# A two-layer hybrid decoder: the attention's meta block last, HGRN's key update ahead of a weight half, and a quarter of the weight halves on GpSimd

## The chip, the cores and the metric

One Trainium2 chip, one core of it. The metric is the device time of one launch in microseconds. Times of three runs are given, and one further execution was taken with the hardware profiler. The engines are called as in the profile: PE is TensorE, DVE is VectorE, ACT is ScalarE, POOL is GpSimd, SP is SyncE.

## The reference

Two layers over 16 meta tokens and 512 real ones (528 columns here), width 2048, all in float32. Each layer is `h <- h + W_out(concat(mixers * silu(gate)))`, and the mixers read one projection `rms_norm(h) @ W_in`:

```python
xn = rms_norm(h, norm_g)
proj = xn @ w_in
oa = hgrn2_mixer(qa, fa, ia, lb, valid)              # 4 heads, gated linear recurrence
qh = rope(rms_norm(qb...), pos); kh = rope(rms_norm(kb...), pos)
yb = swa_sink_attention(qh, kh, vh, sinks)           # 16 heads, window 128, meta keys always visible
yc = multiscale_pool(uc, valid, pool_w, pool_scale)  # causal windows of 2, 4, 8, 16
mixed = concat([ya * silu(ga), yb * silu(gb), yc * silu(gc)])
return h + mixed @ w_out
```

## The kernel before, in words

**Slots and ticks.** Everything is transposed: channels on the 128 partitions, tokens along the free axis. The weight matrices are cut into chunks of 128 output channels, and each chunk is one *slot*, numbered N over both layers and n within a layer (58 slots a layer: 42 of the input projection, 16 of the output projection). A slot has 16 *ticks*, one for each 128-row piece of the contraction. In each tick TensorE makes the three products hi*hi, hi*lo and lo*hi of the float32 operands split into a rounded high part and the rest (`w_hi`, `w_lo`, `x_hi`, `x_lo`), into `ps_gemm`. All other work is laid into these ticks by hand: each engine's program is a loop over slots and ticks with conditions that say what goes there. So each engine has a fixed order, and semaphores alone keep them in step.

**The weight halves.** In slot N, ScalarE rounds the next slot's weights into `w_hi` in four quarters at ticks 2, 5, 8 and 11 (`HI_TICKS`). One tick later another engine subtracts, `w_lo = w_stage - w_hi`, a quarter at a time (`w_low`). That is VectorE (L1213), except for the chunks in `WLO_POOL` (slots 12 to 20 of each layer), which GpSimd does (L544). TensorE waits for a quarter at every fourth tick, on the semaphore of the engine that made it. `lows_before` counts the quarters of each.

**The attention** is done in batches `q` of four heads of one 128-token block `b` (block 0 is the 16 meta tokens). `att_batches` lists them in the order in which they run: in layer 0 blocks 0 to 4, in layer 1 blocks 1 to 4, four batches a block. It starts at slot 11. Each batch has four *cells*, and `CELL_TICKS` says how many ticks a cell of a block lasts (in layer 0: 1.0, 1.6, 1.95, 1.95, 1.95). Behind the last batch the cells last 1.2 ticks. Each step of a batch stands so many cells behind its score product (`..._LAG`):

- `scores` (L947): PE, keys against the queries `a_q_stack`; then L1427, DVE: scale, mask and maximum (`a_p`, `att_stat`); then ACT's exponential (L808)
- `sink_minus_max` (L587), POOL; it waits for all four maxima of the batch
- `probs_meta` (L556, L558), POOL: the part of the probabilities that belongs to the meta keys, as a high and a low part (`a_pmeta`)
- `probs_t` (L961), PE transposes; ACT (L824) and DVE (L1459) split them in `a_pt_hi` and `a_pt_lo`
- `probs_meta_t` (L974), PE: transposes what L558 wrote; DVE spreads it (L1440)
- `values` (L989, L993), PE: it needs L1440 and both low parts of L1459; ACT (L836) and DVE (L1470) take it out
- `denominators` (L599), POOL

In slots 11 to 14 POOL also makes the window sums of the pooling mixer (L575), at ticks 1 to 4: one sum in slot 11, then two, three and four.

**HGRN** runs in slots 21 to 32 of both layers, three slots (48 ticks, counted as `r`) a head. In the first slot DVE takes the chunk out (L1323), prepares gates, keys and queries (`hgrn_prepare`, L1499 to L1506) and makes the first decay totals (L1518). At r = 4, 10, 16 and 22 PE makes a group of products of keys and queries (`hgrn_group`, L1028). Between two groups DVE must decay the keys in place (`hgrn_keys_on`, L1541), which must wait until the group before has read them, and build the next query sets (`hgrn_q_sets`). The products are put into `h_att` through masks (`hgrn_group_out`, L1570). At r = 28 PE transposes the keys (L1057). Within one tick DVE's program takes a held key update (`HELD_R`) first, then the slot's take-out, then gate products and `w_low`, and then the rest of HGRN's steps.

## Time and profile before

| | |
|---|---|
| three runs | 1554.42 us median, 1554.12 to 1554.75 |
| profiled execution | 1554.28 us, span 1552.5 us |
| TensorE busy | 1539.8 us (99%) |
| VectorE busy | 948.6 us (61%) |
| ScalarE busy | 646.5 us (42%) |
| GpSimd busy | 198.0 us (13%), all of it in the pooling, rope and attention parts |
| mean granted clock of TensorE | 0.999 of full speed |

The span is the time from the first to the last instruction of the core, and 1.8 us of the execution's own time lie outside it. A row of the timeline gives the start in us from the span's start, the duration in us, engine, line, operation, and what it writes and reads. "x2" is two such instructions merged. A bracket at its end is the idle time of the engine just before it and who ended it. Matmuls overlap, so TensorE's pace is best read from start to start. Slots of layer 0 that matter here start at 159.30 (12), 177.21 (13), 196.69 (14), 289.00 (19), 306.58 (20), 320.62 (21), 336.21 (22) and 366.88 us (24).

### The profile page before, as it was taken

To read this page: it belongs to the slowest core of one execution; us is meant where nothing else is said; L and a number is where in the kernel's file an instruction comes from. 1 tells how busy PE (TensorE), PEld (TensorE's weight loads), DVE (VectorE), ACT (ScalarE), POOL (GpSimd) and SP (SyncE) were. 2 spreads that over 40 slices of the span, in tenths; PEclk is the share of its full clock that TensorE was granted. 3 is DMA by queue.
4 is the path that set the end of the run, shared out by engine and by line. 5 is a ranking of instruction groups with operands and counts; after the bars stand their busy time and mean duration, and the time that the engine had idled before them with its cause. 6 is when DMAs were issued, how large, how long until landed. Compare 5 with 4: busy or idle time off the path is not lost.

```text
span 1552.5 us, 26362 instructions
## 1 busy us (share of the span) xinstructions
PE 1539.8 (99%) x10456; PEld 1423.3 (92%) x10456; DVE 948.6 (61%) x1829; ACT 646.5 (42%) x1290; POOL 198.0 (13%) x348
## 2 busy tenths in 40 slices
PE   8999999999999999999999999999999999999999
PEld 8999899999999999999998889888999888888888
DVE  6787687777778454343336676876777774442322
ACT  6776566622333232232236665666132343221211
POOL 0112655400000000000000016544000000000000
PEclk9999999999999999999999999999999999999999
DMA  7222111123221232343342221121323122234442
GB/s 280 100 83 82 56 56 64 71 72 97 81 85 55 85 106 96 127 152 134 124 151 85 82 100 64 55 74 64 86 79 109 55 82 104 87 129 144 138 148 68
DMA packets 39163, 151.78 MB, mean 98 GB/s; under 512 B 5360, under 2 KB 14336, under 8 KB 24064
## 3 DMA queue, kind: packets, MB, share of 16 engines
q1 hardware_dynamic: 38608, 149.52, 28.6%
q8 instruction: 83, 1.36, 0.4%
q10 hardware_dynamic: 432, 0.57, 0.1%
q14 instruction: 40, 0.33, 0.1%
HBM read 141.22 MB, written 8.59 MB: 97 GB/s over the span
## 4 chain that ended last, share of the span: by engine, by line
PE 93%; DVE 4%; POOL 1%; issue 1%; DMA 1%; ACT 1%; SPq 0%; POOLq 0%; DVEq 0%; ACTq 0%
PE ps_gemm L1141 79%; PE ps_mix L1028 2%; PE ps_mix L947 2%; PE ps_mix L993 2%; PE ps_mix L961 2%; PE ps_gemm L908 1%; PE ps_gemm L1102 1%; PE ps_gemm L895 1%; DMA x_in<-in_xT 1%; PE ps_mix L895 1%; PE ps_mix L1071 1%; PE ps_mix L1086 1%; PE ps_mix L989 1%; PE ps_mix L1088 0%; DVE h_att L1570 0%
## 5 line engine op out<-in xcount | busy, mean ns | idle before, releaser
L1141 PE MATMUL ps_gemm<-x_hi,w_hi 128*128 128x264 f32 (+3 forms) x2176 | 542.3, 314 | 0.5 <-issue 0.5
L1141 PE MATMUL ps_gemm<-x_hi,w_lo 128*128 128x264 f32 (+3 forms) x2176 | 528.3, 307 | 0.0
L1141 PE MATMUL ps_gemm<-x_lo,w_hi 128*128 128x264 f32 (+3 forms) x2176 | 527.6, 307 | 0.0
L1141 PEld LDWEIGHTS ps_gemm<-x_hi,w_hi 128*128 128x128 f32 x2176 | 353.7, 189 | 20.1 <-issue 0.9
L1141 PEld LDWEIGHTS ps_gemm<-x_hi,w_lo 128*128 128x128 f32 x2176 | 352.1, 188 | 19.4
L1141 PEld LDWEIGHTS ps_gemm<-x_lo,w_hi 128*128 128x128 f32 x2176 | 351.5, 188 | 16.9
L645 ACT ACTIVATE w_hi<-w_stage 128x512 fp32r<-128x512 f32 x464 | 267.0, 618 | 169.1 <-DVE z L1305 122.8
L1213 DVE TENSOR_TENSOR w_lo<-w_stage,w_hi 128x512 fp32r<-128x512 f32 x392 | 258.6, 689 | 78.5 <-ACT w_hi L645 72.5
L1141 PE MATMUL ps_gemm<-mixed_hi,w_lo 128*128 128x264 f32 (+1 forms) x752 | 198.9, 320 | 0.0
L1141 PE MATMUL ps_gemm<-mixed_lo,w_hi 128*128 128x264 f32 (+1 forms) x752 | 198.7, 319 | 0.0
L1141 PE MATMUL ps_gemm<-mixed_hi,w_hi 128*128 128x264 f32 (+1 forms) x752 | 197.6, 318 | 0.0
L1305 DVE TENSOR_TENSOR z<-ps_gemm,res 128x528 f32<-128x528 f32 (+1 forms) x31 | 21.7, 700 | 204.3 <-PE ps_gemm L1141 204.3
L1141 PEld LDWEIGHTS ps_gemm<-mixed_hi,w_hi 128*128 128x128 f32 x752 | 125.0, 188 | 10.9
L1141 PEld LDWEIGHTS ps_gemm<-mixed_hi,w_lo 128*128 128x128 f32 x752 | 124.7, 188 | 10.2
L1141 PEld LDWEIGHTS ps_gemm<-mixed_lo,w_hi 128*128 128x128 f32 x752 | 124.0, 188 | 10.5
L612 POOL COPY tb<-z 32x528 f32<-32x528 f32 (+1 forms) x36 | 24.3, 675 | 723.1 <-DVE z L1323 525.0
L699 ACT ACTIVATE ta<-z 128x528 f32<-128x528 f32 (+1 forms) x40 | 25.5, 639 | 211.9 <-DVE z L1323 211.9
L1323 DVE TENSOR_TENSOR z<-ps_gemm,rstd 128x528 f32<-128x528 f32 (+3 forms) x74 | 51.8, 701 | 99.5 <-PE ps_gemm L1141 98.2
L544 POOL TENSOR_TENSOR w_lo<-w_stage,w_hi 128x512 fp32r<-128x512 f32 x72 | 95.4, 1326 | 1.0 <-ACT w_hi L645 1.0
L1427 DVE CUSTOM_DVE_ANT_0 a_p<-ps_mix,cst,neg_sinks 128x272 f32<-128x272 f32 (+2 forms) x144 | 63.4, 440 | 35.0 <-PE ps_mix L947 28.6
L808 ACT ACTIVATE a_p<-a_p,att_stat 128x272 f32<-128x272 f32 (+2 forms) x144 | 67.1, 466 | 20.7 <-DVE att_stat L1427 20.2
L824 ACT ACTIVATE a_pt_hi<-ps_mix 128x512 fp32r<-128x512 f32 (+1 forms) x64 | 34.8, 544 | 78.6 <-PE ps_mix L961 78.4
(194 smaller groups left out, 1628.2 us busy)
## 6 DMA issues: line engine op xcount, KB each, us to landing
w_stage<-in_w_in SPq DMA_DIRECT2D x82, 1024.0 KB, 4.8
w_stage<-in_w_out SPq DMA_DIRECT2D x32, 1024.0 KB, 5.3
res<-in_xT SPq DMA_DIRECT2D x16, 264.0 KB, 5.3
h1T<-z SPq DMA_DIRECT2D x16, 264.0 KB, 5.7
res<-h1T SPq DMA_DIRECT2D x16, 264.0 KB, 5.3
a_rden<-rden SPq DMA_DIRECT2D x32, 128.0 KB, 4.9
out<-z SPq DMA_DIRECT2D x15, 256.0 KB, 5.6
x_in<-in_xT SPq DMA_DIRECT2D x3, 1056.0 KB, 13.1
```

The costliest lines, as they stand in the source:

```text
L544: pool.tensor_tensor(wl[:, N % 3, ks], wst[:, N % 3, ks], wh[:, N % 2, ks].bitcast(F32), ALU.subtract)\
L645: act.activation(wh[:, N % 2, 4 * q:4 * q + 4], wst[:, N % 3, 4 * q:4 * q + 4], ACT.Copy)\
L808: act.activation(pr[0:nq, Q % 2, i, band(b)], pr[0:nq, Q % 2, i, band(b)], ACT.Exp, scale=-1.0, bias=st_neg[0:nq, Q % 4, i:i + 1], accum_o ...
L824: act.activation(pth[:, first:2, heads], M[:, 2].rearrange("p (s i q) -> p s i q", s=2, i=2)[:, first:2], ACT.Copy)\
L895: ins = pe.matmul(g[:, bank, 0:size], lhs, rhs[:, c:c + size], start=i == 0, stop=i == len(parts_of) - 1)
L947: ins = pe.matmul(M[0:nq, J % 2, band(b)], qT, keys, start=k_part is kh, stop=k_part is kl)
L961: ins = pe.transpose(M[:, 2, c:c + P], pr[:, Q % 2, 2 * pair + i, key:key + P], eye)
L993: last = pe.matmul(o, vs[:, b - 1 + s, kv], part[:, s].rearrange("p i q -> p (i q)"), start=False, stop=s == 1 and part is ptl)
L1141: ins = pe.matmul(g[:, bank, 0:size], ws, xs[:, k, c:c + size], start=tick == 0 and i == 0, stop=tick == TICKS - 1 and i == 2)
L1213: dve.tensor_tensor(wl[:, N % 3, ks], wst[:, N % 3, ks], wh[:, N % 2, ks].bitcast(F32), ALU.subtract)\
L1323: signal(dve.tensor_tensor(halves(dst, c0, w), src, halves(rstd, c0, w), ALU.mult), s_z)
L1427: signal(dve.tensor_tensor_reduce(pr[0:nq, Q % 2, i, band(b)], M[0:nq, J % 2, band(b)], mask, -DH ** -0.5, sink, ALU.add, ALU.min, st_neg[ ...
```

## The change

Four edits.

1. `ATT_ORDER` puts the meta block (block 0) last in layer 0's attention, not first. The load of the reciprocals of the denominators is changed to match the new places. The number and kind of operations stays. Layer 1 has no block-0 batches, and its order stays.
2. In the slots before chunks 22 to 33 of each layer (`HGRN_BLOCKS`), the first of the four quarters of `w_lo` is made by GpSimd. The other three stay on VectorE. GpSimd's program starts it as soon as ScalarE has signalled the quarter of `w_hi`. That is 12 quarters a layer.
3. `HELD_R` now holds 22 too: the key update ahead of the fourth group's output stands ahead of the take-outs and of `w_low` in its tick.
4. `hgrn_totals(16, 128)` (three small operations in `h_tot`) moves from r = 8 to r = 12.

```diff
--- before.py
+++ after.py
@@ -114,9 +114,11 @@
 LEAD_TICKS, TAIL_TICKS, TAIL_CELLS = 1.0, 1.2, 15
 
 
+ATT_ORDER = (1, 2, 3, 4, 0)
+
+
 def att_batches(layer):
-    first = 0 if layer == 0 else 1
-    return [(b, j, kv) for b in range(first, NBLK + 1) for j in range(2) for kv in range(2)]
+    return [(b, j, kv) for b in ATT_ORDER if b or layer == 0 for j in range(2) for kv in range(2)]
 
 
 ATT_B = [att_batches(l) for l in range(DEPTH)]
@@ -154,12 +156,15 @@
 WLO_POOL = range(ATT_SLOT + 1, 21)
 
 
-def low_on_pool(N):
-    return N % NC in WLO_POOL
+HGRN_BLOCKS = range(22, 34)
+
+
+def low_on_pool(N, q):
+    return N % NC in WLO_POOL or (N % NC in HGRN_BLOCKS and q == 0)
 
 
 def lows_before(N, pool):
-    return 4 * sum(low_on_pool(M) == pool for M in range(N))
+    return sum(low_on_pool(M, i) == pool for M in range(N) for i in range(4))
 
 
 def pairs_before(layer, q):
@@ -177,7 +182,7 @@
 H_V_T, H_GROUP, H_GROUP_TICKS, H_K_T, H_INC, H_STATE, H_OUT, H_SQ, H_NORM = 3, 4, 6, 28, 30, 31, 34, 36, 46
 
 
-HELD_R = 16
+HELD_R = (16, 22)
 GROUPS = 4
 GROUP_S = (1, 2, 8, 32)
 
@@ -458,11 +463,11 @@
                 for kv in range(2):
                     rows = slice(64 * kv, 64 * kv + 64)
                     for i in range(4):
-                        real = all_[j, kv, i, blocks - NBLK:].unsqueeze(0).broadcast_to([64, NBLK, P])
+                        real = all_[j, kv, i, 0:NBLK].unsqueeze(0).broadcast_to([64, NBLK, P])
                         sp.dma_start(rdb[rows, i, N_META:].rearrange("p (b q) -> p b q", b=NBLK), real)\
                           .then_inc(s_rdi, 16)
                         if blocks > NBLK:
-                            meta = all_[j, kv, i, 0, 0:N_META].unsqueeze(0).broadcast_to([64, N_META])
+                            meta = all_[j, kv, i, NBLK, 0:N_META].unsqueeze(0).broadcast_to([64, N_META])
                             sp.dma_start(rdb[rows, i, 0:N_META], meta).then_inc(s_rdi, 16)
 
             def load_x(i):
@@ -628,7 +633,7 @@
                     at = att_at(layer, n, tick, DEN_LAG)
                     if at and at[1] == 0:
                         denominators(layer, at[0])
-                    if tick - 1 in HI_TICKS and N + 1 < NTOT and low_on_pool(N + 1):
+                    if tick - 1 in HI_TICKS and N + 1 < NTOT and low_on_pool(N + 1, HI_TICKS.index(tick - 1)):
                         w_low(N + 1, HI_TICKS.index(tick - 1))
 
 
@@ -1128,8 +1133,9 @@
                 for tick in range(TICKS):
                     k = tick if n < N_IN else GATES[tick]
                     if tick % 4 == 0:
-                        pool_low = low_on_pool(N)
-                        pe.wait_ge(s_wlp if pool_low else s_wlo, lows_before(N, pool_low) + tick // 4 + 1)
+                        pool_low = low_on_pool(N, tick // 4)
+                        done = sum(low_on_pool(N, i) == pool_low for i in range(tick // 4 + 1))
+                        pe.wait_ge(s_wlp if pool_low else s_wlo, lows_before(N, pool_low) + done)
                     if n == 0:
                         pe.wait_ge(s_xlo, 16 * layer + tick + 1)
                     if n == N_IN:
@@ -1649,7 +1655,7 @@
                     if r is not None and layer == 0:
                         rope_last(r + 1)
                     h, r = hgrn_at(n, tick)
-                    if r == HELD_R:
+                    if r in HELD_R:
                         hgrn_keys_on(layer, 4 * layer + h, (r - H_GROUP) // H_GROUP_TICKS)
                     for out in chunks_out(N, tick):
                         take_out(out)
@@ -1700,7 +1706,7 @@
                             x_sum((N - 1) // NC + 1, pidx)
                     if tick == POOL_LAST_TICK and pkind == "u":
                         pooling_last(N - 1)
-                    if tick - 1 in HI_TICKS and N + 1 < NTOT and not low_on_pool(N + 1) and N > 2:
+                    if tick - 1 in HI_TICKS and N + 1 < NTOT and N > 2 and not low_on_pool(N + 1, HI_TICKS.index(tick - 1)):
                         w_low(N + 1, HI_TICKS.index(tick - 1))
                     if tick == GATE_LOW_TICK and pkind == "gate":
                         gate_low(N - 1)
@@ -1762,13 +1768,14 @@
                     if r == 1:
                         hgrn_totals(layer, 1, 4)
                     if H_GROUP <= r < H_GROUP + GROUPS * H_GROUP_TICKS and (r - H_GROUP) % H_GROUP_TICKS == 0:
-                        if 0 < r - H_GROUP and r != HELD_R:
+                        if 0 < r - H_GROUP and r not in HELD_R:
                             hgrn_keys_on(layer, H, (r - H_GROUP) // H_GROUP_TICKS)
                         hgrn_group_out(layer, H, (r - H_GROUP) // H_GROUP_TICKS)
                     if r == H_GROUP:
                         hgrn_totals(layer, 4, 16)
                     if r == H_GROUP + H_GROUP_TICKS - 2:
                         hgrn_q_sets(layer, H, 2)
+                    if r == H_GROUP + H_GROUP_TICKS + 2:
                         hgrn_totals(layer, 16, 128)
                     if r == H_GROUP + 2 * H_GROUP_TICKS - 2:
                         hgrn_q_sets(layer, H, 3)
```

The first place is GpSimd's queue in slot 12 of layer 0, from `sink_minus_max` of the batch whose scores are done at tick 1. Before, with meta batches of 16 columns:

```order
L587 TENSOR_TENSOR att_stat<-prm_sb,att_stat 16x4
L575 TENSOR_TENSOR ta<-z 128x528
L556 CAST a_pmeta<-a_p 16x32
L558 TENSOR_TENSOR a_pmeta<-a_p,a_pmeta 16x32
L575 TENSOR_TENSOR tb<-ta 128x528
L599 TENSOR_TENSOR a_den<-att_stat 16x4
L556 CAST a_pmeta<-a_p 16x32
L558 TENSOR_TENSOR a_pmeta<-a_p,a_pmeta 16x32
L544 TENSOR_TENSOR w_lo<-w_stage,w_hi 128x512
```

After, in the same place (the line numbers have moved):

```order
L592 TENSOR_TENSOR att_stat<-prm_sb,att_stat 128x4
L580 TENSOR_TENSOR ta<-z 128x528
L561 CAST a_pmeta<-a_p 128x32
L563 TENSOR_TENSOR a_pmeta<-a_p,a_pmeta 128x32
L580 TENSOR_TENSOR tb<-ta 128x528
L604 TENSOR_TENSOR a_den<-att_stat 128x4
L549 TENSOR_TENSOR w_lo<-w_stage,w_hi 128x512
L561 CAST a_pmeta<-a_p 128x32
L563 TENSOR_TENSOR a_pmeta<-a_p,a_pmeta 128x32
```

The two window sums stay where they were. The batches around them are block-1 batches now, and a weight half has come ahead of the second half of `probs_meta`.

The second place is TensorE's order at the end of layer 0's attention, from the last probability transposes of the last real batch to its values product. Before:

```order
L961 MATMUL ps_mix<-cst,a_p 128x128 x4
L1141 MATMUL ps_gemm<-x_hi,w_hi 128x264 x2
L1141 MATMUL ps_gemm<-x_lo,w_hi 128x264 x2
L1141 MATMUL ps_gemm<-x_hi,w_lo 128x264 x2
L1141 MATMUL ps_gemm<-x_hi,w_hi 128x264 x2
L1141 MATMUL ps_gemm<-x_lo,w_hi 128x264 x2
L1141 MATMUL ps_gemm<-x_hi,w_lo 128x264 x2
L1141 MATMUL ps_gemm<-x_hi,w_hi 128x264 x2
L1141 MATMUL ps_gemm<-x_lo,w_hi 128x264 x2
L1141 MATMUL ps_gemm<-x_hi,w_lo 128x264 x2
L989 MATMUL ps_mix<-a_pmeta_t,a_vmeta 128x512
```

After:

```order
L966 MATMUL ps_mix<-cst,a_p 128x128 x4
L1147 MATMUL ps_gemm<-x_hi,w_hi 128x264 x2
L1147 MATMUL ps_gemm<-x_lo,w_hi 128x264 x2
L1147 MATMUL ps_gemm<-x_hi,w_lo 128x264 x2
L952 MATMUL ps_mix<-a_k_hi,a_q_stack_82 16x16
L952 MATMUL ps_mix<-a_k_lo,a_q_stack_82 16x16
L1147 MATMUL ps_gemm<-x_hi,w_hi 128x264 x2
L1147 MATMUL ps_gemm<-x_lo,w_hi 128x264 x2
L1147 MATMUL ps_gemm<-x_hi,w_lo 128x264 x2
L952 MATMUL ps_mix<-a_k_hi,a_q_stack_83 16x16
L952 MATMUL ps_mix<-a_k_lo,a_q_stack_83 16x16
L994 MATMUL ps_mix<-a_pmeta_t,a_vmeta 128x512
```

Three ticks of gemm lay between the two, and now two, with short scores of the meta batches in them.

The third place is VectorE's order in the first slot of an HGRN head. Before, from `hgrn_prepare`:

```order
L1499 TENSOR_SCALAR h_f<-h_tanh,hgrn_coef 128x528
L1500 TENSOR_SCALAR h_f<-h_f 128x528
L1501 TENSOR_SCALAR h_k<-h_tanh,hgrn_coef 128x528
L1505 TENSOR_TENSOR h_q_set_98<-h_q_set_98,h_f 128x264
L1506 TENSOR_TENSOR h_qp<-h_q_set_98,h_f 128x2x264
L1518 TENSOR_TENSOR h_tot<-h_f 128x264
L1518 TENSOR_TENSOR h_tot<-h_tot 128x132
L1213 TENSOR_TENSOR w_lo<-w_stage,w_hi 128x512
L1541 TENSOR_TENSOR h_k<-h_k,h_f 128x264
```

After:

```order
L1505 TENSOR_SCALAR h_f<-h_tanh,hgrn_coef 128x528
L1506 TENSOR_SCALAR h_f<-h_f 128x528
L1507 TENSOR_SCALAR h_k<-h_tanh,hgrn_coef 128x528
L1511 TENSOR_TENSOR h_q_set_98<-h_q_set_98,h_f 128x264
L1512 TENSOR_TENSOR h_qp<-h_q_set_98,h_f 128x2x264
L1524 TENSOR_TENSOR h_tot<-h_f 128x264
L1524 TENSOR_TENSOR h_tot<-h_tot 128x132
L1547 TENSOR_TENSOR h_k<-h_k,h_f 128x264
```

The quarter of `w_lo` between the totals and the keys is gone from VectorE, and GpSimd has it as its only work there.

## Rows read from the trace of the kernel before

**Rows 1.** The page: busy time by engine (share of the span), instructions

```profile
PE 1539.8 (99%) x10456; PEld 1423.3 (92%) x10456; DVE 948.6 (61%) x1829; ACT 646.5 (42%) x1290; POOL 198.0 (13%) x348
```

**Rows 2.** Waits, whole run: who waited for whom, us, times, longest

```profile
PE ps_mix L974 <- POOL a_pmeta L558: 2.9, 2, 1.6
...
PE ps_mix L1057 <- DVE h_k L1541: 0.7, 2, 0.4
PE ps_mix L1028 <- issue: 0.6, 2, 0.4
...
DVE h_k L1541 <- PE ps_mix L1033: 1.8, 4, 0.5
```

**Rows 3.** Timeline of TensorE in slot 13 of layer 0

```profile
187.00 0.33 PE L974 MATMUL ps_mix<-cst,a_pmeta 128*128 128x128 f32 x1 [1.55 <-POOL a_pmeta L558]
```

**Rows 4.** Timeline of GpSimd ahead of that wait

```profile
181.48 1.07 POOL L575 TENSOR_TENSOR tb<-z 128x528 f32<-128x528 f32 x1
...
185.20 1.26 POOL L544 TENSOR_TENSOR w_lo<-w_stage,w_hi 128x512 fp32r<-128x512 f32 x1
...
186.69 0.25 POOL L558 TENSOR_TENSOR a_pmeta<-a_p,a_pmeta 128x32 fp32r<-128x32 f32 x1
```

**Rows 5.** Timeline: last real batch's transposes, its values product, a short mask

```profile
305.41 0.60 PE L961 MATMUL ps_mix<-cst,a_p 128*128 128x128 f32 x4
...
310.50 0.47 PE L989 MATMUL ps_mix<-a_pmeta_t,a_vmeta 128*128 128x512 f32 x1
...
160.50 0.22 DVE L1427 CUSTOM_DVE_ANT_0 a_p<-ps_mix,cst,neg_sinks 16x16 f32<-16x16 f32 x1
```

**Rows 6.** Timeline of VectorE and GpSimd together in layer 1, and VectorE undisturbed

```profile
930.78 1.75 POOL L544 TENSOR_TENSOR w_lo<-w_stage,w_hi 128x512 fp32r<-128x512 f32 x1
931.40 1.67 DVE L1735 TENSOR_TENSOR a_q_stack<-y,a_q_stack 64x512 fp32r<-64x512 f32 x1
...
225.71 0.69 DVE L1735 TENSOR_TENSOR a_q_stack<-y,a_q_stack 64x512 fp32r<-64x512 f32 x1
```

**Rows 7.** Timeline: first slot of layer 0's second and layer 1's last head

```profile
367.14 0.64 ACT L645 ACTIVATE w_hi<-w_stage 128x512 fp32r<-128x512 f32 x1 [1.99 <-PE ps_gemm L1141]
367.88 0.55 DVE L1499 TENSOR_SCALAR h_f<-h_tanh,hgrn_coef 128x528 f32<-128x528 f32 x1
368.47 0.43 DVE L1500 TENSOR_SCALAR h_f<-h_f 128x528 f32<-128x528 f32 x1
...
370.00 0.71 DVE L1506 TENSOR_TENSOR h_qp<-h_q_set,h_f 128x528 f32<-128x528 f32 x1
371.09 0.81 PE L1028 MATMUL ps_mix<-h_q_set,h_k 128*128 128x192 f32 x4
...
1230.25 0.69 DVE L1506 TENSOR_TENSOR h_qp<-h_q_set,h_f 128x512 f32<-128x512 f32 x1
...
1231.16 0.65 PE L1028 MATMUL ps_mix<-h_q_set,h_k 128*128 128x192 f32 x3
```

**Rows 8.** Timeline: the third group of three heads, and the keys ahead of one

```profile
336.70 0.41 PE L1141 MATMUL ps_gemm<-x_hi,w_lo 128*128 128x264 f32 x2
337.06 0.39 PE L1028 MATMUL ps_mix<-h_q_set,h_k 128*120 128x192 f32 x1
...
382.56 0.90 DVE L1541 TENSOR_TENSOR h_k<-h_k,h_tot 128x264 f32<-128x264 f32 x2
382.71 0.41 PE L1141 MATMUL ps_gemm<-x_lo,w_hi 128*128 128x264 f32 x2
382.95 0.40 PE L1141 MATMUL ps_gemm<-x_hi,w_lo 128*128 128x264 f32 x2
383.56 0.39 PE L1028 MATMUL ps_mix<-h_q_set,h_k 128*120 128x192 f32 x1 [0.20 <-issue]
...
1241.87 0.39 PE L1141 MATMUL ps_gemm<-x_hi,w_lo 128*128 128x512 f32 x1
1242.65 0.39 PE L1028 MATMUL ps_mix<-h_q_set,h_k 128*120 128x192 f32 x1 [0.39 <-issue]
```

## The prediction

> **What bounds the kernel now.** I read the page first. TensorE is busy in 1539.8 of 1552.5 us [rows 1], and the chain that ended last is nearly all TensorE. So the change can win only what TensorE waits, and it loses whatever new waits it makes. Work moved between VectorE and GpSimd counts only through those. The list of TensorE's waits over the whole run comes next [rows 2]. Its largest entry is the transpose at L974, which waited 2.9 us in two waits for GpSimd's `probs_meta` (L558). Then come the key transposes at L1057 (0.7 us in 2 waits for VectorE's `hgrn_keys_on`) and the group products at L1028 (0.6 us in 2). Even if all of it went, that would be about 4 us, 0.27%. After that I read short stretches of the timeline for the distance between a result and the matmul that needs it.
>
> **Meta block last, the start of attention.** Both long waits at L974 lie in slots 12 and 13 of layer 0. One is the third meta batch, whose four score products come in four ticks. The other belongs to a block-1 batch, at 187.00 [rows 3]. The queue in front of that one is readable [rows 4]: GpSimd runs three window sums of 1.07 (one of the three shown), a weight half of 1.26, the small copies, and only then L558, which ends at 186.94. In the changed order slot 12 holds block-1 batches in the same places in which slot 13 held them, but its window has 2 sums, not 3. The same queue is then one sum shorter, and of its 1.55 us about 1.55 - 1.07 = 0.5 stays. The meta batch that waited is gone from there. In slot 13 the block-2 batches take the places they had in slot 14, where L974 did not wait. So: -2.9 + 0.5 = **-2.4 us**.
>
> **Meta block last, the end.** The four meta batches now follow the last real batch in slots 18 and 19, one cell a tick. Before, the tail came there at 1.2 ticks a cell. The place to look at is the last real batch. From its first probability transposes (305.41) to its values product (310.50) there are 5.09 us [rows 5], and VectorE sets them: its low half, slot take-out, output, meta transpose and second low half stand one behind the other, and the values product already starts late. In the order of the change, one tick of gemm fewer stands between the two. A third of a tick is 0.24 us (382.71 to 382.95 in [rows 8]), so a tick is 0.73. Two short masks of the meta batch (0.22 each and its read-out [rows 5], 0.5 in all) are put into VectorE's chain. If the short score products that TensorE gets there cost nothing, the new wait is 0.73 + 0.5 = 1.2; if they fill the 0.5, it is 0.7. I take 0.75. The three meta batches behind it each give GpSimd small operations and a weight half of 1.3 in four ticks, about 2.6 us of work in 3.5. They may wait a little (0 to 1.5 us in all, the upper end being one wait like that of [rows 3]); I take 0.25. So **+1.0 us** (0.7 to 2.7). Matmuls are the same in number and shape, and layer 1's attention order is not touched.
>
> **First quarter of the low halves on GpSimd.** There are 24 of these, one in each of slots 21 to 32 of both layers. GpSimd does nothing else there, and TensorE needs the result a slot later, so being slower costs nothing in itself. What it can cost is VectorE. The trace shows what a low half on GpSimd does to a VectorE operation with two SBUF inputs [rows 6]. VectorE issued the second `a_q_stack` at 931.40, while GpSimd's `w_lo` had been waiting since 930.78. It took 1.67 us; undisturbed, at 225.71, such a one takes 0.69. GpSimd went in between the two and held VectorE's next one up by 1.67 - 0.69 = 0.98 to 0.99 us.
>
> Now the first slot of each HGRN head [rows 7]. ScalarE ends `w_hi`'s first quarter at 367.78. From then GpSimd is free to start. VectorE starts `hgrn_prepare` at 367.88: L1499, L1500, L1501, L1505, L1506 back to back, which end at 370.71, and L1028's first group starts on them at 371.09. Before, VectorE's own copy of this quarter came behind all five, and after it VectorE idled until TensorE's group was done (1.8 us in 4 waits [rows 2]), so taking it off VectorE gives nothing there. After, GpSimd's operation falls into the five. Three of them have one SBUF input, for which the trace shows no collision. But 528 columns take 0.43 us in L1500, against 0.71 in the two-input L1506, so they run at the double rate and I treat them as users of both read paths. The low bound is 0 (GpSimd's 1.3 us are over before the two-input L1505 starts), the middle one 0.6 (L1499 runs beside it, L1500 has to wait for the rest), the high one 0.99. By L1500's rate I take the high one. L1028 starts 0.10 behind its releaser when it waits (383.46 to 383.56 [rows 8]). The margin at 371.09 is 0.38, so 0.28 to 0.29 of the delay is absorbed. Read in the same way, seven heads have margins from 0.36 to 0.45, mean 0.40, and the last 0.22 (1230.94 to 1231.16). Sum: 7 x (0.99 - 0.31) + 0.86 = **+5.6 us**. With 0.6 it is 2.7, with 0 it is 0.
>
> The Trainium skill ("SBUF — State Buffer", Who interferes with whom) says that a VectorE operation in a two-port mode, or with two SBUF inputs against a GpSimd one that reads SBUF, shares a port pair that the first comer holds for its whole instruction; it counts `tensor_scalar` among the two-port ones. The rows agree for two inputs (0.99 us); for `tensor_scalar` no row here shows it. By the rule this term is +5.6, by the collisions shown alone 0.
>
> **Totals later, keys ahead.** In the first slot three small operations (0.6 us with their gaps) leave the place ahead of the second group's keys. The third L1028 group waits for these keys in every head. At 383.56 it starts 0.61 after the last gemm pair, where a pair takes 0.24: 0.36 lost. At 1242.65 the same reading gives 0.55, and in the other six 0.12 (336.70 to 337.06 stands for them) [rows 8]. All are smaller than 0.6, so they go: -1.6. The totals come back before the fourth group, whose margins of about 0.4 shrink by what TensorE gained; the two heads that gained most lose 0.25 again. Net **-1.4 us**. Putting the keys at tick 22 ahead of a low half of 0.69, with the other quarter gone from VectorE, ends L1057's waits even if GpSimd holds the keys for 0.8: **-0.7 us** [rows 2].
>
> **Sum:** -2.4 + 1.0 + 5.6 - 1.4 - 0.7 = +2.1 us against the profiled execution's 1554.28, which is 0.14 below the median of the three runs: **1556.4 us**, 0.13% more. About 0.2% (3.1 us) is what a measurement of this kernel can tell from no change, so I forecast "the same" with a lean to slower.
>
> **The rivals.**
> - No collision in `hgrn_prepare`: the three one-input operations run beside GpSimd's. For: no row shows such a pair. Against: their rate. Then 1556.4 - 5.6 = 1550.8. If only L1499 runs beside it, 1553.5. Chances 0.22 and 0.10.
> - Slower by the handover to the meta batches: from where VectorE's chain of five operations is over 5.6 us, each further 0.7 us operation in it is a full wait, and GpSimd's queue repeats the 1.4 us wait of the old third batch in slot 19. For: the four-tick batches are those that waited before. Against: slot 19 has no window sums. It costs 3 us more: 1559.4. Chance 0.13.
> - More collisions than one a head: `hgrn_keys_on` or `gate_product` in the second slot meet the low half too, in heads where no margin is left. L1057 waited in only 2 of 8 heads [rows 2], which speaks against. At 0.3 us a head it is 8 x 0.3 = 2.4 more, 1558.8. Chance 0.08.
> - The forecast has 0.47, and its own range is 1554.5 to 1558.3.
>
> **How the numbers follow.** The range 1550.4 to 1559.2 takes in the case without collision at its low end and most of the two slower ones. Faster by over 0.2% means below 1551.3: most of the case without collision, 0.13, and 0.03 of the others. Slower means above 1557.5: 0.11 of the forecast and 0.18 of the two slower rivals. So 0.16, 0.55, 0.29.
>
> **What would show it.** Right: L1028 waits about 0.7 us once in each head, behind `hgrn_prepare`, whose L1500 (or L1499) takes 1.4 us, not 0.43; GpSimd's `w_lo` there takes over 1.3. L974 in slot 12 keeps a wait near 0.5, none is left in slot 13, and the values product of the last real batch waits about 1.2. L1057 waits no more. Wrong: `hgrn_prepare` keeps its durations (the first rival), or L974 still waits over 1 us near 167 and 187, or it waits in slot 19.

## The result, and the profile after

The changed kernel takes 1558.38 us (median of 9 runs, 1556.99 to 1559.06), the kernel before 1554.24 in the same comparison (9 runs, 1553.98 to 1554.88). The ratio is 1.0025, 95% interval 1.0016 to 1.0034: 4.1 us or 0.25% slower. That is 2.0 us above the predicted 1556.4, inside the range, and past the 1557.5 up to which the prediction called it "the same": it lies on the side that it named "slower" and gave 0.29. The interval of the ratio has 0.2% in it, so this measurement does not decide between "the same" and "slower". The profiled execution took 1558.38, with a span of 1556.5 against 1552.5 before, so the two traces have the whole difference in them.

The page of the changed kernel, busy time by engine, against [rows 1]:

```profile
PE 1542.1 (99%) x10456; PEld 1424.8 (92%) x10456; DVE 949.8 (61%) x1805; ACT 646.0 (42%) x1290; POOL 228.3 (15%) x372
```

24 low halves went from VectorE to GpSimd (30 us more there), and VectorE is no less busy: 1.2 us more, with 24 operations fewer. 24 operations of 0.69 us are 16.6 us, so about 18 us came back as longer ones. TensorE has the same 10,456 matmuls and is busy 2.3 us longer with them, which is the first trace of something that I had no term for.

The list of waits of the changed kernel (who waited for whom: us, times, longest), against [rows 2]:

```profile
PE ps_mix L1033 <- DVE h_qp L1512: 4.1, 8, 0.7
PE ps_gemm L913 <- DVE w_lo L1219: 2.6, 1, 2.6
...
PE ps_mix L994 <- DVE a_pt_lo L1465: 1.0, 2, 0.6
...
PE ps_mix L952 <- DVE att_stat L1433: 0.4, 1, 0.4
PE ps_gemm L900 <- DVE h_square_lo L1242: 0.3, 1, 0.3
```

Line numbers from here on are those of the changed kernel, 5 or 6 higher: L1033 is the group product (L1028 before), L979 the transpose that waited at L974, L1505 and L1506 the first two operations of `hgrn_prepare` (L1499, L1500), L1512 its last (L1506), L549 GpSimd's low half (L544), L1219 VectorE's. What waited at L974 and L1057 before is gone from the list; L1033 stands there eight times, once per head, behind the last operation of `hgrn_prepare`. The 0.3 at L900 is in layer 1 (at 1270.0).

The timeline of the second head's first slot shows why, against [rows 7]:

```profile
365.30 0.71 DVE L1329 TENSOR_TENSOR h_vt<-ps_gemm,rstd 128x528 f32<-128x528 f32 x1 [0.52 <-DVE y L1647]
...
366.01 1.28 POOL L549 TENSOR_TENSOR w_lo<-w_stage,w_hi 128x512 fp32r<-128x512 f32 x1 [11.28 <-ACT w_hi L650]
366.04 1.54 DVE L1505 TENSOR_SCALAR h_f<-h_tanh,hgrn_coef 128x528 f32<-128x528 f32 x1
...
367.62 0.43 DVE L1506 TENSOR_SCALAR h_f<-h_f 128x528 f32<-128x528 f32 x1
...
369.16 0.71 DVE L1512 TENSOR_TENSOR h_qp<-h_q_set,h_f 128x528 f32<-128x528 f32 x1
...
369.92 1.41 PE L1033 MATMUL ps_mix<-h_q_set,h_k 128*128 128x192 f32 x7 [0.52 <-DVE h_qp L1512]
```

GpSimd starts at 366.01, VectorE's `tensor_scalar` at 366.04. The latter takes 1.54 us instead of 0.55, and ends 0.29 after GpSimd's end (367.29): its work was done behind GpSimd's, not beside it. The other four operations keep their durations. The heads are alike in this (L1505 takes 1.545 to 1.605), with one difference in the first head of each layer, here that of layer 0:

```profile
319.10 1.60 DVE L1505 TENSOR_SCALAR h_f<-h_tanh,hgrn_coef 128x528 f32<-128x528 f32 x1
...
319.13 1.29 POOL L549 TENSOR_TENSOR w_lo<-w_stage,w_hi 128x512 fp32r<-128x512 f32 x1 [12.34 <-ACT w_hi L650]
```

VectorE's start is on record 0.03 ahead of GpSimd's, and still it is VectorE that waits. So with starts this close, the order of the recorded starts doesn't tell who goes first.

To see where the 4 us lie I took from the timeline when each slot's first L1147 matmul starts, in both traces, and compared how long each slot lasts. "Without the quarter" is the experiment e1 below. The starts are read to 0.01 us, so a line is good to about 0.02.

| stretch | changed - before, us | without the quarter - before, us |
|---|---|---|
| start, to slot 11 of layer 0 | -0.05 | -0.21 |
| slots 12 to 20 of layer 0 (attention) | -2.41 | -2.43 |
| first slot of a head, 8 | +6.20 (0.73 to 0.77, the last 0.94) | 0.00 |
| second slot of a head, 8 | -2.76 | -3.09 |
| third slot of a head, 8 | +0.90 (0.29 and 0.61, the last of each layer) | +0.01 |
| slot 33 of layer 0 to slot 1 of layer 1, 27 slots with next to nothing but gemm | +1.80 (0.07 each) | 0.00 |
| rest of layer 1 (0.29 of it in slot 14) | +0.35 | +0.03 |
| sum | +4.0 | -5.7 |

Two lines of it were in no term of mine: the third slots and the 27 gemm slots. The last ones show in a view of windows. For 530 to 690 us, before and then changed (columns: busy us and number of instructions of PE, PEld, DVE, ACT, POOL, then TensorE's clock, DMA share, GB/s):

```profile
530.00:690.00 160.00, 160.00 (x1317) 160.00 (x1316) 70.10 (x106) 47.18 (x84) 0.00 (x0) 1.00 0.35 117
```

```profile
530.00:690.00 160.00, 160.00 (x1310) 160.00 (x1309) 69.71 (x106) 47.16 (x84) 0.00 (x0) 1.00 0.35 117
```

TensorE waits for nothing here in either, at the same granted clock, with the same program, and passes 7 matmuls fewer in 160 us. By their starts, a slot's 96 matmuls take 11.68 us before and 11.75 after: 121.7 and 122.4 ns each.

The 0.29 in slot 14 of layer 1 is a longer wait at the first product of the slot behind it (0.15 in the kernel before):

```profile
994.22 0.47 PE L1147 MATMUL ps_gemm<-x_hi,w_hi 128*128 128x512 f32 x1 [0.44 <-issue]
```

It is long only in the three kernels that have a quarter on GpSimd in the first slots of the heads: 0.44 in the changed one, 0.45 in e5 and 0.35 in e6 below, against 0.15 in the ten others. Why is not shown.

### The profile page after: what moved, and what is told of

Read it like the earlier page. It is cut to its first block, busy times and chain, and to the rows that moved or that the text cites. A ratio compares the mean times of both kernels' runs of the same rounds, so it can differ in the third digit from the quotient of the medians.

```text
span 1556.5 us, 26352 instructions
## 1 busy us (share of the span) xinstructions
PE 1542.1 (99%) x10456; PEld 1424.8 (92%) x10456; DVE 949.8 (61%) x1805; ACT 646.0 (42%) x1290; POOL 228.3 (15%) x372
## 4 chain that ended last, share of the span: by engine, by line
PE 92%; DVE 5%; issue 1%; ACT 1%; DMA 1%; SPq 0%; POOL 0%; DVEq 0%; POOLq 0%; ACTq 0%
PE ps_gemm L1147 78%; PE ps_mix L1033 3%; PE ps_mix L952 2%; PE ps_mix L998 2%; PE ps_mix L966 2%; PE ps_gemm L913 1%; DVE h_f L1505 1%; PE ps_gemm L900 1%; PE ps_gemm L1107 1%; DMA x_in<-in_xT 1%; PE ps_mix L900 1%; PE ps_mix L994 1%; PE ps_mix L1091 0%; PE ps_mix L1076 0%; PE ps_mix L1093 0%
## 5 line engine op out<-in xcount | busy, mean ns | idle before, releaser
L1147 PE MATMUL ps_gemm<-x_hi,w_hi 128*128 128x264 f32 (+3 forms) x2176 | 543.0, 314 | 0.5 <-issue 0.4
L1147 PE MATMUL ps_gemm<-x_lo,w_hi 128*128 128x264 f32 (+3 forms) x2176 | 528.1, 307 | 0.0
L1147 PE MATMUL ps_gemm<-x_hi,w_lo 128*128 128x264 f32 (+3 forms) x2176 | 528.0, 307 | 0.0
L1147 PEld LDWEIGHTS ps_gemm<-x_hi,w_hi 128*128 128x128 f32 x2176 | 353.4, 189 | 20.1 <-issue 0.9
L1147 PEld LDWEIGHTS ps_gemm<-x_hi,w_lo 128*128 128x128 f32 x2176 | 351.8, 188 | 19.4
L1147 PEld LDWEIGHTS ps_gemm<-x_lo,w_hi 128*128 128x128 f32 x2176 | 351.9, 188 | 16.8
L1219 DVE TENSOR_TENSOR w_lo<-w_stage,w_hi 128x512 fp32r<-128x512 f32 x368 | 242.5, 689 | 77.2 <-ACT w_hi L650 72.2
L1147 PE MATMUL ps_gemm<-mixed_lo,w_hi 128*128 128x264 f32 (+1 forms) x752 | 199.5, 321 | 0.0
L1147 PE MATMUL ps_gemm<-mixed_hi,w_lo 128*128 128x264 f32 (+1 forms) x752 | 198.8, 320 | 0.0
L1147 PE MATMUL ps_gemm<-mixed_hi,w_hi 128*128 128x264 f32 (+1 forms) x752 | 198.4, 319 | 0.0
L549 POOL TENSOR_TENSOR w_lo<-w_stage,w_hi 128x512 fp32r<-128x512 f32 x96 | 126.9, 1323 | 344.5 <-ACT w_hi L650 344.5
L1147 PEld LDWEIGHTS ps_gemm<-mixed_hi,w_hi 128*128 128x128 f32 x752 | 124.8, 188 | 10.9
L1147 PEld LDWEIGHTS ps_gemm<-mixed_lo,w_hi 128*128 128x128 f32 x752 | 124.5, 188 | 10.4
L1147 PEld LDWEIGHTS ps_gemm<-mixed_hi,w_lo 128*128 128x128 f32 x752 | 124.5, 188 | 10.3
```

Source lines behind the costliest of these rows:

```text
L549: pool.tensor_tensor(wl[:, N % 3, ks], wst[:, N % 3, ks], wh[:, N % 2, ks].bitcast(F32), ALU.subtract)\
L1147: ins = pe.matmul(g[:, bank, 0:size], ws, xs[:, k, c:c + size], start=tick == 0 and i == 0, stop=tick == TICKS - 1 and i == 2)
L1219: dve.tensor_tensor(wl[:, N % 3, ks], wst[:, N % 3, ks], wh[:, N % 2, ks].bitcast(F32), ALU.subtract)\
```

## The experiments

Two theories, each with a rival. **Theory 1:** the GpSimd quarter costs because it meets VectorE's operations on the way to a product, above all L1505; the rival is that the moved totals and keys, or GpSimd's part as such, cost it. **Theory 2:** the pace of the pure gemm slots is a state that TensorE's stream falls into, not a property of an edit; the rival is that it belongs to the work on GpSimd. The ratios are to the kernel before, run beside each.

### e1, e2, e3, e4: the change taken apart

e1 and e2, from the changed kernel:

```diff
-HGRN_BLOCKS = range(22, 34)
+HGRN_BLOCKS = range(0)                              # e1
+HGRN_BLOCKS = (23, 24, 26, 27, 29, 30, 32, 33)      # e2
```

e3 is the kernel before with the new order alone, e4 the kernel before with the keys and totals alone:

```diff
+ATT_ORDER = (1, 2, 3, 4, 0)                         # e3, with att_batches and load_recips as in the change
-HELD_R = 16
+HELD_R = (16, 22)                                   # e4, with the two lines of the vector block as in the change
-                        hgrn_totals(layer, 16, 128)
+                    if r == H_GROUP + H_GROUP_TICKS + 2:
+                        hgrn_totals(layer, 16, 128)
```

e1: 

> The changed kernel with every low weight half of the HGRN slots back on VectorE; meta block last, totals later and keys ahead stay. Theory 1 (GpSimd's quarter holds up L1505, the first operation of hgrn_prepare, and so the first group product): L1505 takes 0.55 us again instead of 1.55, the eight waits of L1033 (4.1 us in the list of waits) are gone, and the time is the kernel before less about 2.4 for attention and 2.1 to 2.8 for the third groups, 1549.1 to 1549.8. Rival (the first group waits because of the moved totals or keys, not because of GpSimd): L1033 still waits about 0.5 eight times and the time stays at 1557 to 1558. Theory 2 (the matmuls of the slots that hold nothing but gemm came every 122.4 ns in the changed kernel against 121.7 before, about 1.8 us in all, and this cadence is a state that depends on where the stream stands, not on any one edit): either cadence may show here; with the slower one the time is 1550.9 to 1551.6. Its rival (the cadence belongs to the work on GpSimd): 121.7 here.

e2: 

> The changed kernel with the first quarter on GpSimd only for the weights that are made ready in the second and third slot of each head (16 of the 24), back on VectorE in the first slots. Theory 1 (the price is the meeting with L1505 in the first slots): 5.3 us of waits at L1033 go, what is left on GpSimd costs 0 to 1 us in the last slots of a layer, 1549.5 to 1550.8, or 1551.3 to 1552.6 with the slower matmul cadence. Rival (a quarter on GpSimd costs about the same wherever it lies): a third of the price goes, about 1556.5. If the quarters on GpSimd are of use anywhere, this one is faster than the kernel without them.

e3: 

> The kernel before with the meta block last in layer 0, nothing else. My terms were -2.4 at the start and +1.0 at the end, so 1552.9; the slot table of the changed kernel says -2.35 for all of attention, so 1551.9. With the slower matmul cadence 1.8 more. L974's two waits of 1.5 us are gone in any case; L994's one of 0.6 is there. Rival (the gain is given back at the handover to the meta batches): 1554 or more.

e4: 

> The kernel before with the keys of the fourth group ahead of the low half and the last totals behind the third group's keys, nothing else. My terms were -1.4 and -0.7: 1552.2. If part of the gain in the changed kernel came from the quarter that VectorE had lost, some of the waits of the third and fourth group and of the key transposes stay, 1552.8 to 1553.5. Rival (the later totals delay the fourth group by as much): 1554.3. With the slower matmul cadence 1.8 more.

| kernel | us, median (range, runs) | ratio, 95% interval |
|---|---|---|
| e1, no quarter on GpSimd | 1548.87 (1548.62 to 1549.65, 5) | 0.9964 (0.9951 to 0.9976) |
| e2, quarter in second and third slots | 1551.59 (1549.54 to 1552.37, 11) | 0.9979 (0.9970 to 0.9987) |
| e3, meta block last alone | 1551.83 (1551.58 to 1552.55, 11) | 0.9984 (0.9975 to 0.9993) |
| e4, keys and totals alone | 1551.37 (1550.80 to 1551.82, 11) | 0.9979 (0.9971 to 0.9988) |

Without the quarter the same change is 5.5 us faster than before. The list of TensorE's waits of e1 is short (L1033 is not in it):

```profile
PE ps_gemm L913 <- DVE w_lo L1219: 2.3, 1, 2.3
PE ps_mix L920 <- DVE z L1245: 1.5, 1, 1.5
PE ps_mix L994 <- DVE a_pt_lo L1465: 1.0, 2, 0.6
```

The same place as above, in e1's timeline of VectorE:

```profile
364.32 0.71 DVE L1329 TENSOR_TENSOR h_vt<-ps_gemm,rstd 128x528 f32<-128x528 f32 x1 [0.52 <-DVE y L1647]
365.06 0.55 DVE L1505 TENSOR_SCALAR h_f<-h_tanh,hgrn_coef 128x528 f32<-128x528 f32 x1
365.65 0.43 DVE L1506 TENSOR_SCALAR h_f<-h_f 128x528 f32<-128x528 f32 x1
```

The totals and keys are as in the changed kernel, so they did not make the waits. The two good edits add up: e3 takes 2.6 us off 1554.4 and e4 takes 3.0, together 5.6, and e1 measures 5.5. e3's slot table has -2.47 for attention, e4's -3.1 for the second slots.

e2 is where theory 2 comes in. Its runs lie at two levels: 1549.54 to 1550.21 (4 runs) and 1551.53 to 1552.37 (7 runs), nothing between. The profile was taken at the upper one (1551.91), and its gemm slots have the slower pace:

```profile
530.00:690.00 160.00, 160.00 (x1309) 160.00 (x1309) 67.44 (x103) 45.47 (x82) 0.00 (x0) 1.00 0.33 112
```

The means of the two levels are 2.0 us apart, near the 1.8 us that 27 slots of 0.067 make. No profile was taken at the lower level, so that it has the faster pace is inferred from the time, not shown. (The changed kernel has 8 runs from 1558.20 up and one at 1556.99.) e1, e3 and e4 have 121.7 ns there.

### e5, e6: the quarter alone, and later

e5 is the kernel before with `HGRN_BLOCKS = range(22, 34)` and `low_on_pool(N, q)` of the change, and the meta block, the keys and the totals where they were. e6 is the changed kernel with one more wait on GpSimd:

```diff
                 pool.wait_ge(s_whi, 4 * N + q + 1)
+                layer, n = divmod(N, NC)
+                if n in HGRN_BLOCKS and (n - 22) % 3 == 0:
+                    pool.wait_ge(s_hk, 4 * layer + (n - 22) // 3 + 1)
```

e5: 

> The kernel before with the first quarter of the low weight halves of the HGRN slots on GpSimd, nothing else. The slot table of the changed kernel against the one without that quarter gives 0.76 in each of eight first slots and 0.3 to 0.9 in the last slots of each layer: 7.1 us, so 1561.5, and 1563.3 with the matmul cadence of 122.4 ns. L1033 waits about 0.5 us eight times behind L1505 of 1.55 us. My term of +5.6 alone would give 1560.0. Rival (the moved totals or keys made that price, or a part of it): less than 1559.

e6: 

> The changed kernel, all 24 quarters on GpSimd, but in the first slot of each head GpSimd starts its quarter only when hgrn_prepare is done (it waits for the same semaphore as the first group). Theory 1 (only the meeting with L1505 costs): L1505 takes 0.55 us, L1033 waits no more, and the time is that of the kernel with the quarter in the other two slots alone, 1549.6 with the cadence of 121.7 and 1551.6 with that of 122.4. The totals (0.43 and 0.30) meet GpSimd instead and take up to 1.3 longer, before VectorE idles for the group. Rival (the first slots can't bear a quarter on GpSimd at any time, because the totals and then the second group's keys come late): 1553 or more, with waits of the second group.

e5: 1563.45 us (1562.75 to 1563.49, 5 runs), ratio 1.0057 (1.0044 to 1.0070). e6: 1550.82 (1550.18 to 1551.44, 11 runs), ratio 0.9976 (0.9968 to 0.9985).

e6 settles theory 1. The same quarter in the same slots on the same engine, 3.0 us later, meets other operations: the totals, which VectorE does before it idles. Its timeline (lines 3 higher than in the changed kernel), GpSimd, VectorE, TensorE:

```profile
368.37 1.53 POOL L552 TENSOR_TENSOR w_lo<-w_stage,w_hi 128x512 fp32r<-128x512 f32 x1 [14.29 <-DVE h_qp L1515]
```

```profile
365.39 0.55 DVE L1508 TENSOR_SCALAR h_f<-h_tanh,hgrn_coef 128x528 f32<-128x528 f32 x1
...
368.33 0.43 DVE L1527 TENSOR_TENSOR h_tot<-h_f 128x264 f32<-128x264 f32 x1
368.80 1.26 DVE L1527 TENSOR_TENSOR h_tot<-h_tot 128x132 f32<-128x132 f32 x1
370.32 0.43 DVE L1550 TENSOR_TENSOR h_k<-h_k,h_f 128x264 f32<-128x264 f32 x1 [0.26 <-PE ps_mix L1041]
```

```profile
368.60 1.14 PE L1036 MATMUL ps_mix<-h_q_set,h_k 128*128 128x192 f32 x6
```

VectorE loses about the same, 0.96 us (1.26 against 0.30), still idles 0.26 behind it, and TensorE starts its group without a wait. GpSimd's own operation takes 1.53 instead of 1.28 behind VectorE's first total, which had started 0.04 earlier. The first slots cost 0.00 in its slot table. The time is 1.2 us above the 1549.6 that was expected, and below the rival's 1553. What e6 takes more than e1 (1.9 us) lies in the last slots of the layers (0.23 and 0.64), in the second slots (0.5 in all), where VectorE's keys meet GpSimd, in slot 14 of layer 1 (0.19, the wait named above), and in the start of the kernel.

e5 came out at my number for the slower pace, but its profile has the faster one (1317 matmuls in the window), so the agreement is by chance, and my sum for it with that pace (1561.5) was 2.0 us short. The list of its waits tells where (first L1033, as in the changed kernel):

```profile
PE ps_mix L1033 <- DVE h_qp L1512: 4.2, 8, 0.7
PE ps_mix L979 <- POOL a_pmeta L563: 2.9, 2, 1.6
PE ps_mix L1062 <- DVE h_k L1547: 2.6, 2, 1.3
```

The key transposes at L1062 waited 0.4 at most before [rows 2], now 1.3 in the last head of each layer. VectorE's timeline ahead of the first of them, and the transposes:

```profile
487.80 1.48 DVE L1401 SCALAR_TENSOR_TENSOR z<-ta,z 128x528 f32<-128x528 f32 x1
489.32 0.71 DVE L1407 SCALAR_TENSOR_TENSOR z<-z,y 128x528 f32<-128x528 f32 x1
491.33 0.69 DVE L1219 TENSOR_TENSOR w_lo<-w_stage,w_hi 128x512 fp32r<-128x512 f32 x1 [1.30 <-ACT w_hi L650]
491.94 0.88 DVE L1547 TENSOR_TENSOR h_k<-h_k,h_tot 128x256 f32<-128x256 f32 x2
```

```profile
492.87 0.66 PE L1062 MATMUL ps_mix<-cst,h_k 128*128 128x128 f32 x4 [1.25 <-DVE h_k L1547]
```

`gate_product` met GpSimd's low half (1.48 against 0.71), and the keys stand last. In the changed kernel the keys have been put ahead of that low half and the wait does not arise, so the edits are not independent: the keys' move pays for more when the quarter is on GpSimd.

### e7, e8, e10: what sets the pace of the gemm slots

e7 is e1 with two operations that do nothing of use (e10: three), ahead of the last head's take-out in layer 0; e8 is e2 without chunk 33, that is without the quarter in the last HGRN slot.

```diff
                     if r == H_OUT:
+                        if H == 3:
+                            for _ in range(2):          # e10: range(3)
+                                link(dve.tensor_tensor(hk[:], hk[:], hk[:], ALU.subtract))
                         hgrn_take_out(H)
```

```diff
-HGRN_BLOCKS = (23, 24, 26, 27, 29, 30, 32, 33)
+HGRN_BLOCKS = (23, 24, 26, 27, 29, 30, 32)           # e8
```

e7: 

> The kernel without any HGRN quarter on GpSimd, with two idle VectorE operations of 0.7 us (a tile that is dead by then, less itself) ahead of the head's take-out in the last HGRN slot of layer 0. They only make the square of that head late, so that L900 waits 0.6 to 0.7 us just ahead of the slots that hold nothing but gemm. Theory 2 (the cadence is a state that the wait in this place leaves behind): with the cadence of 122.4 the time is 1548.9 + 0.65 + 1.8 = 1551.3, in some runs or in all, and in the profile one of the two cadences stands through all of these slots. Rival (the cadence needs work on GpSimd): 121.7 in the profile and 1549.5 in every run.

e8: 

> The kernel with the quarter on GpSimd in the second and third slots of the heads, less the one in the last slot of each layer (14 quarters are left). There GpSimd met L1407 (1.67 us instead of 0.71), and L900 waited 0.2 to 0.3 behind it in layer 0 and 0.5 in layer 1. Theory 2: without this wait the cadence is 121.7 in all runs and the time is that of the kernel with no quarter on GpSimd, 1548.9 to 1549.2. Rival (the cadence comes from the other quarters): the two levels of 1550 and 1551.8 stay. Whether the 14 quarters gain anything is seen here too: below 1548.5 if they do.

e10: 

> The kernel without any HGRN quarter on GpSimd and with three of the idle VectorE operations ahead of the last head's take-out in layer 0, where there were two. The wait at L900 ahead of the slots of pure gemm grows from 0.23 to about 0.95 us. Theory 2 in its first form (any wait in this place leaves the slower cadence behind): 122.4 ns through those slots and 1548.9 + 0.95 + 1.8 = 1551.7. In its second form (it depends on where in its round the stream starts again, so on the length of the wait too): either cadence, 1549.9 with that of 121.7, always the same or mixed from run to run.

e7: 1551.15 us (1550.61 to 1551.56, 11 runs), ratio 0.9978 (0.9969 to 0.9987). e8: 1549.43 (1548.84 to 1549.88, 6 runs), ratio 0.9967 (0.9955 to 0.9979). e10: 1551.81 (1551.47 to 1552.41, 11 runs), ratio 0.9982 (0.9973 to 0.9991). The window of 530 to 690 us, of e7 and then of e8:

```profile
530.00:690.00 160.00, 160.00 (x1310) 160.00 (x1309) 67.59 (x103) 45.60 (x82) 0.00 (x0) 1.00 0.34 112
```

```profile
530.00:690.00 160.00, 160.00 (x1318) 160.00 (x1317) 67.76 (x103) 45.75 (x82) 0.00 (x0) 1.00 0.33 112
```

e7 has no work on GpSimd in any HGRN slot and yet the slower pace; e8 has 14 quarters there and the faster. So the rival falls: the pace does not belong to GpSimd's work. e7's time came out as expected, with a smaller wait: the slot grew by 0.22, not by 0.6 to 0.7. e10 has the slower pace too, with 0.70 of idle time at L900 and a slot that grew by 0.98:

```profile
498.10 0.36 PE L900 MATMUL ps_gemm<-h_square_hi,ones 128*128 128x264 f32 x1 [0.70 <-DVE h_square_lo L1242]
```

The first form of theory 2 does not hold either: e6 has that wait (its last HGRN slot of layer 0 is 0.23 longer) and the faster pace in its profile, and e2's runs lie at two levels. What stands is this. In each of the four profiles with the slower pace (changed, e2, e7, e10) the first product at L900 in slot 32 of layer 0 starts late, 0.24 to 0.30 us behind the matmul before it (0.99 in e10), where 0.12 is usual; the eight profiles of kernels without that wait (before, e1, e3, e4, e5, e8 and the two below) all have the faster one; with it (0.30), e6 does too. The pace is also set at this place: the first 48 gemm matmuls behind the L900 products come every 122.4 to 122.5 ns in those four and every 121.9 to 122.0 in the other nine, which then settle at 121.7. The pace ahead of L900 does not decide it: the last 24 matmuls there came every 121.7 ns in e2, which then has the slower pace, and every 122.2 in the kernel before, which then has the faster. The wait can leave the slower pace behind, and does not have to. What it is in the engine is open.

e8 also says that such quarters on GpSimd bring nothing: it measures within 0.6 us of e1, on the slower side, and 0.2 above the range expected. From slot 12 on the two profiles differ by under 0.1 us in all; the rest is the start of the kernel. Eight of its 14 quarters do meet VectorE, as in the second slots of the changed kernel: six the keys (L1547 takes 1.17 to 1.39 instead of 0.42), two `gate_product` (L1401, 1.47 and 1.64 instead of 0.71). These meetings delay nothing that TensorE waits for. The quarters were on VectorE in places where it had time.

### e9: the handover to the meta batches, stretched

e1, with the meta batches' cells 1.2 or 1.4 ticks apart:

```diff
-CELL_TICKS = ({0: 1.0, 1: 1.6, ...
+CELL_TICKS = ({0: 1.2, 1: 1.6, ...      # e9_meta_14: 1.4
```

1.2: 

> The kernel without any HGRN quarter on GpSimd, with the cells of the meta batches 1.2 ticks apart instead of 1.0. At 1.0 three waits stand at the handover (L952 0.5, L994 0.75 over its usual distance, L979 0.16: 1.4 us). Theory (VectorE's chain of take-out, masks and low halves is too dense when the meta batches follow with one cell a tick): half or all of the 1.4 us goes, 1547.5 to 1548.3. Rival (the 5 us between the last real batch's transposes and its values product hold anyway): 1548.9. Second rival (the tail ends later and meets the first HGRN head): 1549.3 or more, with new waits in slots 20 and 21.

1.4: 

> The same with 1.4 ticks between the cells of the meta batches. Theory: all of the 1.4 us goes, 1547.5. Second rival, from here on likelier than with 1.2: the last values products come so late that their rows meet the first head, 1549.3 or more.

1.2: 1548.55 us (1548.09 to 1549.54, 5 runs), ratio 0.9962 (0.9950 to 0.9975). 1.4: 1548.07 (1547.77 to 1548.59, 5 runs), ratio 0.9958 (0.9946 to 0.9971). The handover in the changed kernel (e1 has the same 0.2 us earlier), and then with 1.4:

```profile
291.68 0.18 PE L952 MATMUL ps_mix<-a_k_hi,a_q_stack 128*16 128x16 f32 x1 [0.35 <-DVE att_stat L1433]
...
292.50 0.47 PE L994 MATMUL ps_mix<-a_pmeta_t,a_vmeta 128*128 128x512 f32 x1 [0.61 <-DVE a_pt_lo L1465]
```

```profile
292.48 0.17 PE L952 MATMUL ps_mix<-a_k_hi,a_q_stack 128*16 128x16 f32 x1
...
293.05 0.47 PE L994 MATMUL ps_mix<-a_pmeta_t,a_vmeta 128*128 128x512 f32 x1 [0.37 <-DVE a_pt_lo L1465]
```

The idle times at the handover shrink by 0.7 us (in e1 0.36, 0.61 and another 0.10 at L979, with 1.4 the 0.37 alone), slots 12 to 20 by 0.80, and the time by 0.8: the theory's direction, a little over half of its size. The chain from the last real batch's transposes to its values product keeps its 0.37. With 1.4 the kernel is the fastest of all here, 6.4 us or 0.42% below the kernel before and 10.3 us below the changed one; against e1 the 0.8 us is near what such a comparison can tell, and 1.2 alone can't be told from e1 by its time, though its slots 12 to 20 are 0.69 shorter; its 1548.55 is 0.25 above the range expected.

## Why the prediction was right, and where it was off

**The start of attention, -2.4.** Right in kind. The two waits of 1.5 us are gone. Of the 0.5 that I left at L974 in slot 12 there is nothing, in this list or in the timeline, so the queue with one window sum less had margin that I did not read. Slots 12 to 20 together gained 2.41 (2.47 in e3) where I had -1.4 for both ends. With the end at +1.0, the start is worth -3.4: mis-sized by 1.0. Half of that is the 0.5 that did not stay. Most of the other half is a wait that I had not counted, at the first product of slot 16:

```profile
215.05 0.48 PE L1141 MATMUL ps_gemm<-x_hi,w_hi 128*128 128x264 f32 x2 [0.39 <-issue]
```

e4, in the old order, has it too (0.39 at 215.17); with the new order, in the changed kernel, e1 and e3, it is gone.

**The end of attention, +1.0.** Right. Waits of 1.0 in 2 at L994 stand where e4, in the old order, has 0.4 in 1, and 0.4 at L952 is new: +1.0. GpSimd's queue, for which I took 0.25, makes one short wait, too short for the list: 0.11 us at L979 (306.68). e9 supports the cause, the density of VectorE's work at one cell a tick: with more room between the cells L952 waits no more.

**The quarter on GpSimd, +5.6.** Right in mechanism, place and number of waits, and 0.6 short: 6.2 in the slot table, 4.1 of it in the list of waits at L1033, which counts only what lies beyond a usual gap. I had chosen the high end (0.99 us lost per head) from the rate of L1500; L1505 lost 0.99. That it would be L1505 rather than L1500 I had as an alternative ("L1500 (or L1499)"); the middle case, L1499 beside GpSimd, did not occur in any head. That case was also added up wrongly: with 0.6 in place of 0.99 the sum gives 2.5, not 2.7. One sign did not come: GpSimd's `w_lo` took 1.28 to 1.29 there, not over 1.3. e1, e2 and e6 each took the meeting away in a different manner and each time the first slots returned to 0.00. The Trainium skill ("SBUF — State Buffer", Who interferes with whom) gives this: the first comer holds the shared pair for its whole instruction and the other is fully blocked, and `tensor_scalar` is among the operations that can take the pair. The trace agrees in that VectorE's operation ends 0.29 us behind GpSimd's in every head. Who came first is not always to be read from the starts: in six heads GpSimd's is 0.03 ahead, in the first head of each layer VectorE's is.

**Totals and keys, -1.4 and -0.7.** Right in sign, mis-sized: -2.76 in the second slots of the changed kernel and -3.1 when made alone. I counted only waits with the list's or a large gap's evidence, 0.36, 0.55 and 0.12 a head; the slots gained 0.18 to 0.81 each (e1).

**More collisions, a rival with 0.08.** Its meetings happened in every head. In the second slots GpSimd's low half met `hgrn_keys_on` six times (L1547 takes 1.19 to 1.39 instead of 0.42) and `gate_product` twice, in the last head of each layer (L1401, 1.49 and 1.63 instead of about 0.70). The first of them:

```profile
343.18 1.30 POOL L549 TENSOR_TENSOR w_lo<-w_stage,w_hi 128x512 fp32r<-128x512 f32 x1 [22.77 <-ACT w_hi L650]
...
343.56 1.20 DVE L1547 TENSOR_TENSOR h_k<-h_k,h_tot 128x256 f32<-128x256 f32 x1
```

They cost only 0.3 us in all (-2.76 against -3.09 in the slot table). A third meeting was in no rival, `gate_product` in the third slot of each layer's last head, where `hgrn_take_out` and the square follow behind it. VectorE in the changed kernel:

```profile
495.40 1.67 DVE L1407 SCALAR_TENSOR_TENSOR z<-z,y 128x528 f32<-128x528 f32 x1
...
499.36 0.71 DVE L1242 TENSOR_TENSOR h_square_lo<-tb,h_square_hi 128x528 fp32r<-128x528 f32 x1 [1.34 <-ACT h_square_hi L866]
```

L1407 takes 1.67 against 0.71 undisturbed, the square is late, and L900 waits: 0.90 us. Together that is 1.2 us where the rival had 2.4. What decides the price is not the meeting but whether TensorE waits for what stands behind it.

**What had no term.** +1.8 us for 27 gemm slots at 122.4 ns a matmul, and 0.35 in layer 1, most of it the wait in slot 14. The sentence that failed is "So the change can win only what TensorE waits, and it loses whatever new waits it makes": TensorE's busy time itself grew by 2.3 us. The sum, term by term, is -1.0 (attention), +0.6, -0.7, +0.9, +1.8 and +0.3 against mine, +1.9 in all: -1.7 and +3.6, so the total was nearer than its parts. My range had room for this only because it was wide for other reasons.

## What to carry to other kernels

Before an elementwise piece goes to GpSimd, list what VectorE runs while GpSimd holds it, and move the piece until its partner is one that nothing waits for: the same quarter cost 6.2 us beside `hgrn_prepare` and 0.0 beside the totals, 3.0 us later. An engine with idle time next to the piece needs no relief; here all of the gain came from order (the meta block, the keys, the totals), and the fastest version has no HGRN quarter on GpSimd at all. And when a change of a few us is taken apart, compare the slots that the change doesn't touch first: here they held 1.8 of the 4.0 us.

## What the runs showed of the hardware

- A stream of equal matmuls without any wait (128x128 on 264 columns, granted clock 1.00) has at least two steady paces in these traces, 121.7 and 122.4 ns each. One held for 27 slots, some 2,600 matmuls, through a trace, until the next stretch with other work. The starts show a round of 24 matmuls in the faster one (2,920 ns) and one of 48 in the slower one (5,873 ns). The layer's stretch of 512-column matmuls had 231.7 ns in every trace.
- One program's runs can lie at two levels about as far apart as the two paces make (e2: 4 runs and 7 runs, 2.0 us apart; only the upper one was profiled, with the slower pace). The slower pace begins behind a matmul that starts 0.24 to 0.99 us after the one before it, instead of 0.12, in four of five profiles with such a wait, and never appeared in a profile without one.
- A GpSimd `tensor_tensor` of 128x512 (1.28 us) held up a VectorE `tensor_scalar` with one SBUF input by 0.99 us (0.55 to 1.54), a `scalar_tensor_tensor` with two by 0.96 (0.71 to 1.67) and a `tensor_tensor` of 132 columns by 0.96 (0.30 to 1.26). A later comer lost less: the `tensor_tensor` of 256 columns that started 0.38 behind GpSimd's lost 0.78 (0.42 to 1.20). In all of these VectorE's operation ended 0.15 to 0.6 us behind GpSimd's, the longer ones later.
- GpSimd can be the one held up: in e6 its `tensor_tensor` took 1.53 us, not 1.28, when a VectorE `tensor_tensor` of 264 columns had started 0.04 earlier.
